# Head of each layer reordered, tensors laid out tile by tile, and the last tiles of two norms rearranged

### Which function is being tuned?

```python
proj = x @ w_in                     # u (512) | gmlp u, v (256 + 256) | pool (512) | 3 gates (3 x 1024)
y_a = ssm_branch(u)                 # complex diagonal scan of 32 groups x 64 states, GELU, GLU
y_b = gelu(gu) * (tril(W_s) @ LN(gelu(gv)) + b)          # chunks of 128 positions
y_c = (mean over the last 2/4/8/16 rows - row) @ w_pool * scale
mix = (sum_i sigmoid(gate_i) * (y_i @ w_br_i)) @ w_o
x1 = LN(alpha * x + mix)            # first norm
h = x1 @ w_up
y = causal depthwise conv of width 3 over h
x_out = LN(alpha * x1 + (gelu(y_gate) * y_val) @ w_down) # second norm
```

### What does the change do?

The inputs, the residuals and the output lie in DRAM tile by tile. Layer 0's first tile of x and first weight are loaded in four parts, and TensorE multiplies each part as it comes. The projections of tiles 3 and 4 and two REORDERs move from ahead of the slots into slots 0 and 1, with later fills shifted; VectorE's tables come in another order, and the second half of the rotation has buffers of its own and is finished after the first scan step. In the second norm the residuals of tiles 3 and 4 are loaded into rows of gb that the down projection has finished with, after the products of tile 1. In both norms the mean, variance and rsqrt of tiles 3 and 4 come earlier in the order of VectorE and ScalarE. The store of hso, the load of wglu and some other small transfers are also issued at other places.

```diff
-    xT0 = din("xT0", [128, KC, NT])
+    xq, xs0 = din("xq", [4, 128, KC, 512]), din("xs0", [128, KC, 128])
-    w_in = din("w_in", [L, 128, KC, O4])
+    w_in = din("w_in", [L, 3, 128, KC, 512])
-    res = [nc.dram_tensor(f"res{i}", [128, KC, NT], F32, kind="Internal").ap() for i in range(3)]
+    res = [(nc.dram_tensor(f"res{i}", [4, 128, KC, 512], F32, kind="Internal").ap(),
+            nc.dram_tensor(f"res_s{i}", [128, KC, 128], F32, kind="Internal").ap()) for i in range(3)]
+    def of_tile(t, i, a, b):
+        return t[0][i, :, a:b] if i < 4 else t[1][:, a:b]
...
-    pool.dma_start(out=xb[:, :, 0:512], in_=xT0[:, :, 0:512]).then_inc(d_xb[0], 16)
-    pool.dma_start(out=w_first[:], in_=w_in[0, :, :, 0:O1]).then_inc(d_wu, 16)
+    for i in range(4):
+        pool.dma_start(out=xb[:, 2 * i:2 * i + 2, 0:512], in_=xq[0, :, 2 * i:2 * i + 2]).then_inc(d_x0[i], 16)
+        pool.dma_start(out=w_first[:, 2 * i:2 * i + 2], in_=w_in[0, 0, :, 2 * i:2 * i + 2]).then_inc(d_x0[i], 16)
+    G.ok(pool.iota(iot_i[:], [[1, 128]], base=0, channel_multiplier=0))
+    load_x(1)
+    load_x(2)
...
+        rot_b = [(ry, rs2, rs3), (at("ry_b", 17408, [128, 1024]), at("rs2_b", 21504, [128, 1024]), at("rs3_b", 95744, [128, 1024]))]
...
-        fills = ((("mb", 0), ("g", 0), ("xs", 0), ("p", 0), ("p", 1), ("v", 1)),
-                 (("p", 2), ("p", 3), ("b", 0), ("w", 0), ("g", 1), ("v", 2)),
-                 (("p", 4), ("p", 5), ("p", 6), ("g", 2), ("v", 3)),
-                 (("p", 7), ("b", 1), ("p", 8), ("p", 9), ("w", 1), ("g", 3), ("v", 4)),
-                 (("ys", 0), ("p", 10), ("p", 11), ("p", 12), ("g", 4)),
-                 (("b", 2), ("p", 13), ("p", 14), ("w", 2)),
-                 (("p", 15), ("p", 16), ("b", 3), ("w", 3)),
-                 (("b", 4), ("w", 4), ("l", 0)))
+        fills = ((("mb", 0), ("u", 3), ("u", 4), ("v", 1), ("g", 0)),
+                 (("uu", 1), ("uu", 2), ("v", 2), ("g", 1)),
+                 (("xs", 0), ("p", 0), ("p", 1), ("p", 2), ("p", 3), ("b", 0), ("w", 0), ("v", 3), ("g", 2)),
+                 (("p", 4), ("p", 5), ("p", 6), ("p", 7), ("b", 1), ("v", 4), ("g", 3)),
+                 (("ys", 0), ("w", 1), ("p", 8), ("p", 9), ("p", 10), ("g", 4)),
+                 (("p", 11), ("b", 2), ("w", 2), ("p", 12)),
+                 (("p", 13), ("p", 14), ("p", 15), ("b", 3)),
+                 (("p", 16), ("w", 3), ("b", 4), ("w", 4), ("l", 0)))
...
+            def first_up():
+                b = [free("u", 0, cc) for cc in range(4)]
+                for k in range(KC):
+                    if k % 2 == 0:
+                        pe.wait_ge(d_x0[k // 2], 32)
+                    for cc in range(4):
+                        i = pe.matmul(b[cc], w_u[:, k, cc * 128:cc * 128 + 128], xb[:, k, 0:512], start=k == 0, stop=k == KC - 1)
+                        if k == KC - 1:
+                            i.then_inc(ring_full, 1)
...
-            pe.wait_ge(d_wu, 16 * (l + 1))
-            UP(0)
+            if l == 0:
+                first_up()
+            else:
+                pe.wait_ge(d_wu, 16)
+                UP(0)
             UP(1)
+            KP()
             UP(2)
             REORDER(0)
-            KP()
-            UP(3)
             XTR()
             X(0)
-            UP(4)
-            REORDER(1)
-            REORDER(2)
             pe.wait_ge(d_wg, 16 * (l + 1))
             VP(0)
...
# ScalarE, act_branches
+            u_evict(0)
+            u_evict(1)
             rotation(0)
-            u_evict(0)
-            rotation(1)
-            u_evict(1)
             u_evict(2)
             uu_evict(0)
-            u_evict(3)
             xt_evict()
-            u_evict(4)
+            rotation(1)
             magu_fill(0)
             magu_fill(1)
-            t_order()
-            uu_evict(1)
-            uu_evict(2)
             gelus_v(0)
+            t_order(0)
...
# VectorE, dve_branches
+            table_part(CA[:, 0], wide(C_r), over_c(up_r), wide(C_i), over_c(up_i), ALU.subtract, CA_done)
+            table_part(CA[:, 1], wide(C_r), over_c(up_i), wide(C_i), over_c(up_r), "neg", CA_done)
             rot_angles(0)
-            table_part(CA[:, 0], wide(C_r), over_c(up_r), wide(C_i), over_c(up_i), ALU.subtract, CA_done)
+            table_part(XT[:, 0], wide(bb[:, 0]), over_c(rev_r), wide(bb[:, 1]), over_c(rev_i), ALU.subtract, XT_done)
+            k_rows()
             rot_finish(0)
+            table_part(XT[:, 1], wide(bb[:, 1]), over_c(rev_r), wide(bb[:, 0]), over_c(rev_i), ALU.add, XT_done)
             rot_angles(1)
-            table_part(CA[:, 1], wide(C_r), over_c(up_i), wide(C_i), over_c(up_r), "neg", CA_done)
-            table_part(XT[:, 0], wide(bb[:, 0]), over_c(rev_r), wide(bb[:, 1]), over_c(rev_i), ALU.subtract, XT_done)
-            rot_finish(1)
-            k_rows()
-            table_part(XT[:, 1], wide(bb[:, 1]), over_c(rev_r), wide(bb[:, 0]), over_c(rev_i), ALU.add, XT_done)
...
                 S(n)
+                if n == 0:
+                    rot_finish(1)
...
# first_norm: act_norm, then dve_norm
+                squares(4, 0)
+                finish(2, 1)
+                squares(4, 1)
+                take_mean(3)
+                squares(4, 2)
+                squares(4, 3)
+                rsqrt(3)
+                finish(2, 2)
+                finish(2, 3)
+                take_mean(4)
+                finish(3, 0)
+                rsqrt(4)
...
+                variance(3)
                 for k in range(4, 8):
                     scale(2, k)
-                variance(3)
-                for k in range(8):
+                scale(3, 0)
+                scale(3, 1)
+                variance(4)
+                for k in range(2, 8):
                     scale(3, k)
-                variance(4)
...
# norm_units, then norm: sp_norm, act_norm, dve_norm
+            gbf = at("gbf", 0, [128, NPAIR, 1088])
             for u in range(20):
+                if u > 11:
+                    i, q = u // 4, u % 4
+                    buf = gbf[:, 8 + 2 * q:10 + 2 * q, 0:512] if i == 3 else gbf[:, 16:18, 128 * q:128 * q + 128]
+                    tab.append((buf, (d_xt, 128 * (l + 1)), (d_st, 128 * (l + 1)), None))
+                    continue
...
-                    waiting = waiting[6:]
+                    waiting = waiting[6:12]
                 for u in range(20):
                     put(u)
+                    if u == 3:
+                        sp.wait_ge(prod_full, 40 * m + 16)
+                        for v in range(12, 20):
+                            load(v)
...
+                squares(4, 0)
+                take_mean(3)
+                rsqrt(3)
+                for q in range(1, 4):
+                    squares(4, q)
+                finish(3, 0)
+                take_mean(4)
+                finish(3, 1)
+                finish(3, 2)
                 rsqrt(4)
+                finish(3, 3)
...
+                for dc in range(lead):
+                    add(4, dc)
+                variance(3)
+                scale(3, 0)
+                for dc in range(lead, 8):
+                    add(4, dc)
+                scale(3, 1)
+                scale(3, 2)
                 variance(4)
+                scale(3, 3)
                 for q in range(4):
                     scale(4, q)
```

More of the change, by code:

```diff
@@ L136, in _build @@
     bandm = din("bandm", [128, NBAND])
-    yT = dout("yT", [128, KC, NT])
+    yq, yq_s = dout("yq", [4, 128, KC, 512]), dout("yq_s", [128, KC, 128])
     o_ssm_p = dout("o_ssm_p", [L, 128, 2, 16])
@@ L206, in _build @@
     loads_of = {}
+    d_xt, d_st = nc.alloc_semaphore("d_xt"), nc.alloc_semaphore("d_st")
     d_const, out_done = nc.alloc_semaphore("d_const"), nc.alloc_semaphore("out_done")
-    d_xb = [pool_sem(f"d_xb{i}") for i in range(5)]
+    d_xb = [None] + [pool_sem(f"d_xb{i}") for i in range(1, 5)]
     shuf_done = nc.alloc_semaphore("shuf_done")
@@ L219, in _build, with load_x @@
     d_wu, d_wg, d_wp, d_wl, d_wt, d_band = [pool_sem(nm) for nm in ("d_wu", "d_wg", "d_wp", "d_wl", "d_wt", "d_band")]
+    d_wglu = pool_sem("d_wglu")
+    d_x0 = [pool_sem(f"d_x0{i}") for i in range(4)]
     sp.dma_start(out=spm[0][:], in_=smallp[0]).then_inc(d_const, 16)
     sp.dma_start(out=spm[1][:], in_=smallp[1]).then_inc(d_const, 16)
-    pool.dma_start(out=xb[:, :, 0:512], in_=xT0[:, :, 0:512]).then_inc(d_xb[0], 16)
-    pool.dma_start(out=w_first[:], in_=w_in[0, :, :, 0:O1]).then_inc(d_wu, 16)
+    def load_x(i):
+        c0, n = TILES[i]
+        pool.dma_start(out=xb[:, :, c0:c0 + n], in_=of_tile((xq, xs0), i, 0, KC)).then_inc(d_xb[i], 16)
+    for i in range(4):
[4 more added lines that the diff above has]
+    load_x(2)
     V.ok(dve.memset(ones_bf[:], 1.0))
+    dve.wait_ge(*G.newest)
+    V.ok(dve.tensor_copy(iot[:], iot_i[:]))
     pool.wait_ge(*V.newest)
@@ L234, in _build @@
         G.ok(pool.affine_select(rows, rows, [[128, 2], [1, 136]], ALU.is_equal, 0.0, base=-7, channel_multiplier=-8), shuf_done)
```

(124 more changed lines are left out.)

35 lines of the change are left out of this document (11 added, 24 removed).

### What did one profiled run look like?

How to read it: one execution, slowest core, us unless ns; L and a number is a source line. 1 busy time by engine, 2 the same in 40 slices (tenths; PEclk the granted TensorE clock), 3 DMA queues, 4 the chain that set the end, 5 groups by cost and what they waited for, 6 DMA issues and landing times. The chain is left out here.

```text
span 2314.9 us, 36548 instructions; the slowest of 8 cores (2300.8 to 2314.9 us)
## 1 busy us (share of the span) xinstructions
PE 2044.8 (88%) x12416; PEld 1005.8 (43%) x12416; DVE 1526.7 (66%) x2324; ACT 1008.4 (44%) x1629; POOL 171.8 (7%) x221
## 2 busy tenths in 40 slices
PE   4788899999799999899457888999996999998994
PEld 2454344444344444444324543544443444444443
DVE  7487544447799999534464874544477999994344
ACT  4444333337555555243434443322374555551443
POOL 2001000002200000000110010000021000000000
PEclk9798999999799999999777989999998999999997
DMA  9314463122244321122353143531322443211223
GB/s 164 78 29 104 82 121 58 39 83 91 85 77 78 69 42 32 57 64 82 109 94 66 29 115 71 121 58 39 101 82 75 79 77 69 42 32 57 73 82 101
DMA packets 129313, 173.95 MB, mean 75 GB/s; under 512 B 44366, under 2 KB 81454, under 8 KB 126796
## 3 DMA queue, kind: packets, MB, share of 16 engines
q0 software_dynamic: 25232, 70.46, 18.3%
q1 hardware_dynamic: 103900, 101.17, 14.4%
HBM read 192.45 MB, written 50.06 MB: 105 GB/s over the span
## 5 line engine op out<-in xcount | busy, mean ns | idle before, releaser
L1816 PE MATMUL ps<-xb,wup 128*128 128x512 bf16 x2816 | 633.4, 383 | 34.4 <-DVE y L1902 18.0
L1816 PEld LDWEIGHTS ps<-xb,wup 128*128 128x128 bf16 x2816 | 272.9, 99 | 374.9 <-issue 70.5
L1902 DVE SCALAR_TENSOR_TENSOR y<-ps,spm,y 128x1023 f32<-128x1023 f32 (+1 forms) x352 | 426.5, 1274 | 13.2 <-ACT y L1853 12.9
L1940 PE MATMUL ps<-gb,wdn 128*128 128x512 bf16 (+1 forms) x1760 | 329.8, 350 | 13.2 <-DVE y L1902 13.2
L1315 ACT ACTIVATE th<-ps,halfb 128x512 f32<-128x512 f32 (+1 forms) x240 | 149.6, 623 | 371.1 <-PE ps L1290 368.0
L1290 PE MATMUL ps<-xb,wm 128*128 128x512 bf16 (+1 forms) x1440 | 293.5, 347 | 0.0
L1940 PEld LDWEIGHTS ps<-gb,wdn 128*128 128x128 bf16 x1760 | 158.8, 98 | 183.6 <-issue 19.6
L1327 DVE SCALAR_TENSOR_TENSOR mA<-th,ps 128x512 f32<-128x512 f32 (+1 forms) x160 | 97.3, 608 | 172.4 <-PE ps L1302 165.9
L1853 ACT ACTIVATE y<-ps,spm 128x1024 f32<-128x1024 f32 x176 | 210.5, 1217 | 0.0
L1290 PEld LDWEIGHTS ps<-xb,wm 128*128 128x128 bf16 x1440 | 130.3, 98 | 135.9
L1828 ACT ACTIVATE y<-y 128x1024 f32<-128x1024 f32 x88 | 92.9, 1056 | 123.6 <-DVE y L1909 123.5
(11 more groups left out here) (295 smaller groups left out, 2528.5 us busy)
## 6 DMA issues: line engine op xcount, KB each, us to landing
wup<-w_up POOLq DMA_DIRECT2D x44, 512.0 KB, 6.1
wm<-w_m POOLq DMA_DIRECT2D x12, 1088.0 KB, 10.1
res<-xh SPq DMA_DIRECT2D x24, 512.0 KB, 2.8
xy<-res SPq DMA_DIRECT2D x24, 512.0 KB, 5.7
wdn<-w_dn POOLq DMA_DIRECT2D x22, 512.0 KB, 8.1
res<-xy SPq DMA_DIRECT2D x18, 512.0 KB, 2.8
dz<-zst SPq DMA_DIRECT2D x16, 512.0 KB, 3.5
zf<-dz SPq DMA_DIRECT2D x16, 512.0 KB, 6.3
```

The costliest lines, as they stand in the source:

```text
L1816: x = pe.matmul(slot(nn)[:, 512 * hf:512 * hf + 512], w[:, k, j, :], xb[:, k, c0:c0 + 512], start=k == 0, stop=k == KC - 1)
L1902: tok[j] = V.ok(dve.scalar_tensor_tensor(y, slot(use + j)[:, 0:1024 - sh], taps(ch)[2 - sh], y, ALU.mult, ALU.add), tap_done if sh == 2 el ...
L1940: x = pe.matmul(pb, wdn[:, k, dc * 128:(dc + 1) * 128], gb[:, phys(k), c0:c0 + n], start=k == 0, stop=k == NPAIR - 1)
```

### How long did it take before?

| | before |
|---|---|
| median of 3 runs | 2315.2 us (2313.82 to 2315.45) |
| the profiled execution's own time | 2316.51 us |
| span of its slowest core (core 1) | 2314.9 us |
| spans of the eight cores | 2300.8 to 2314.9 us |
| TensorE matmuls busy | 2044.8 us, 88% |
| VectorE busy | 1526.7 us, 66% |
| ScalarE busy | 1008.4 us, 44% |
| granted TensorE clock, mean of core 1 | 0.941 |

### What was expected?

The prediction took the kernel as bound by TensorE for most of its span and by chains of waits where layers begin and end; 21 + 23 + 4 + 5 = 53 us gave 2262 us, between 2236 and 2288 us.

### Faster or slower?

Faster: a run takes 2.3% less time than it did.

The changed kernel takes 2261.9 us (median of four runs, 2259.03 to 2263.31), against 2314.5 us (2312.52 to 2315.45) for the kernel before: a ratio of 0.9772, 95% interval 0.9755 to 0.9789, or 53 us less. Two more timed runs of the changed kernel were disturbed, with one die at a lower clock throughout, and are left out of the comparison.

What follows compares the result with a forecast made beforehand.

Steps and rivals of the forecast that it cites:

- Second norm: End of the second norm in both layers: two buffer stores and reloads, 10.4 us an end, leave the path; 21 us.
- the step that counted the transfers alone: End of the second norm: only the transfers leave the path, 10.4 us; adds, sums and scalings stay.
- Branch stage: Head between first projections and slots, both layers: two thirds of TensorE's idle time, 20 us, plus 3 us for clock.
- 3 us of clock: Head of both layers, at clocks of 0.75 and 0.61: 3 us claimed for the clock.
- The rival: Slots set the scan: moved projections delay matmuls, evictions and merge weights more than norms save; about 2325 us, slower 0.04.
- First load: Start of layer 0: three quarters of the first tile multiplied during the load, 4 us; layer 1 still waits.
- First norm: Up projection's 14.9 us wait for the last variance: variance 4 comes ahead of six scalings, about 5 us back.
- Layout: Tile-wise layout in DRAM: given nothing by itself.

### Why the prediction came out right, and where it missed

The changed kernel took 2261.9 us against 2314.5 us, 53 us less. The main cause is the order of work and the buffers at three places where TensorE waited for other engines or for transfers: putting one back alone cost 27 us for the branch stage, 24 us for the second norm and 12 us for the first norm. Putting the DRAM layout back alone cost nothing (2261.1 us). The prediction, 2262 us between 2236 and 2288 us, had the right places and nearly the right sum. That the sum is met so closely is luck: the first norm brought about twice its forecast, the split first load brought nothing, and the parts put back one by one add up to more than the whole.

**Second norm, 21 us forecast.** It was to come from two stores and two reloads of residual buffers that stood on the chain, 3.02 + 2.19 + 2.78 + 2.42 = 10.4 us for each of the two layers. Putting the norm back cost 24 us (2285.6 us), and the same four transfers came back on the chain of waits, 13.1 us at the end of layer 1. With the early loads kept and only the order and the one set of buffers of mean, variance and rsqrt put back, the kernel took 2270.7 us. So about 15 us are the early loads and about 9 us the order; in the stages from the down projection on alone they are 17.4 and 5.4 us. The new order on the old ring of buffers was not tried. So the total was right, but the step that counted the transfers alone was not: it left out the order. With the early loads kept, the old order made TensorE wait 11.1 us for tile 4's squares behind tile 3's scalings at the end of layer 1, against 3.5 us with the new order.

**Branch stage, 23 us forecast.** It was two thirds of TensorE's idle time between the first projections and the slots (15.8 and 13.6 us), and 3 us of clock. Putting the branch stage back cost 27 us (2288.6 us), 23.5 us of it in the two branch stages. The mechanism holds: VectorE's work there is the same (149.6 us before and 150.3 us after in layer 1), the waits for the reordered projection U fell from 26.7 to 13.6 us, and the scan begins earlier. These are TensorE's matmuls of U with the table Tt in layer 1, eight in each step of the scan, before and after (count, shortest, median and longest in ns, first and last start):

```profile
L543 PE MATMUL ps<-U,Tt x64: 216/219/314, 1262.4 to 1378.1; 128*128 128x128 bf16 x64
L573 PE MATMUL ps<-U,Tt x64: 216/229/315, 1203.7 to 1331.2; 128*128 128x128 bf16 x64
```

The stage begins at 1180.0 us before and at 1153.2 us after. So the first of them comes 82.4 us into the stage before and 50.5 us after, 32 us earlier, the last one 20 us earlier (198.1 and 178.0 us), and the merge 13.5 us earlier. The rival, that the moved projections would delay the slots and the merge weights behind them and give 2325 us, was right in its first part: from the first to the last of these matmuls it takes 127.5 us instead of 115.7 us. The earlier start outweighs that. At the end of the two branch stages nothing was gained. Before, TensorE waited 16.7 us for the first merge weights and 4.0 us for sg, ScalarE's gate of the GLU; after, it waits 9.0 us for zb, the GLU's input from GpSimd, and 12.6 us for sg. The 3 us of clock did not show: with the branch stage put back TensorE's matmuls in the two stages were busy 339.6 us, as in the changed kernel, and only its idle time grew, from 98.1 to 121.5 us.

Where TensorE idled, its clock was low. It was granted 0.61 of full speed, a mix of its 1.2 and 2.4 GHz levels, in the 30 us of layer 1's head in which it was busy 16.37 us, and 0.941 over the whole span; after the change the mean is 0.950. Of the 54.7 us between the two spans, 38.6 us are less idle time of TensorE and 16.1 us less time in the same 12416 matmuls. No run changed the clock without changing an order of work, so what the clock brought by itself is not known. The Trainium skill ("TensorE: Matmul & The Clock Gate", "What's actually happening") says that activity releases the throttle; that the stretch in which TensorE was busy for little more than half had the lower clock agrees with it.

**First load, 4 us forecast.** Three quarters of the first tile's matmuls were to hide behind the load. They did, but it gave nothing: the last part landed at 30.6 us, where the load left whole had landed at 25.2 us, and the second tile's x landed later too, so the second projection ended at 47.2 us, against 41.4 us with the load left whole. Left whole, the kernel took 2259.2 us. That is 3 us less, with overlapping intervals; a gain of 4 us from the split is ruled out.

**First norm, 5 us forecast.** This term was mis-sized: with the first norm alone put back the kernel took 2273.9 us, 12 us more. The two up stages were 10.7 us longer and the stages of w_o ahead of them 2.2 us shorter, so 8.5 us of it lie there. The forecast held that moving tile 4's variance ahead of six scalings helps TensorE's wait of 14.9 us little, since those scalings still precede the convolution on VectorE. But the gain was on VectorE itself. The timeline before the change, in layer 0, at the variances and first scalings of tiles 3 and 4:

```profile
594.48 1.23 DVE L1516 TENSOR_TENSOR xh<-xh,mean 128x1024 f32<-128x1024 f32 x1 [1.61 <-ACT rstd L1465]
...
609.41 0.97 DVE L164 TENSOR_TENSOR rstd<-mean 128x128 f32<-128x128 f32 x1 [2.01 <-ACT mean L1461]
...
610.92 5.94 PE L1816 MATMUL ps<-xb,wup 128*128 128x512 bf16 x16 [6.95 <-DVE rstd L172]
...
611.75 0.42 DVE L1516 TENSOR_TENSOR xs<-xs,mean 128x256 f32<-128x256 f32 x1 [0.98 <-ACT rstd L1465]
...
617.65 9.61 DVE L1902 SCALAR_TENSOR_TENSOR y<-ps,spm,y 128x1023 f32<-128x1023 f32 x8 [2.24 <-ACT y L1853]
...
621.46 16.15 PE L1816 MATMUL ps<-xb,wup 128*128 128x512 bf16 x64 [4.60 <-DVE y L1902]
```

and after the change:

```profile
582.89 7.08 PE L1913 MATMUL ps<-xb,wup 128*128 128x512 bf16 x32
...
586.13 1.22 DVE L1581 TENSOR_TENSOR xh<-xh,mean 128x1024 f32<-128x1024 f32 x1
...
595.68 0.41 DVE L1581 TENSOR_TENSOR xs<-xs,mean 128x256 f32<-128x256 f32 x1
...
602.29 9.61 DVE L1999 SCALAR_TENSOR_TENSOR y<-ps,spm,y 128x1023 f32<-128x1023 f32 x8 [2.23 <-ACT y L1950]
...
606.10 15.62 PE L1913 MATMUL ps<-xb,wup 128*128 128x512 bf16 x64 [16.13 <-DVE y L1999]
```

Before, VectorE stood idle 1.61, 2.01 and 0.98 us there for ScalarE's mean and rsqrt; now the scalings follow each other without these gaps. From TensorE's first up matmul to VectorE's first convolution it took 617.65 - 585.84 = 31.8 us before and 602.29 - 575.10 = 27.2 us after. The difference, 4.6 us, is the sum of the three gaps. TensorE's waits do not show it. Until it went on behind the first convolution they were 0.5, 4.2, 6.9 and 4.6 us, 16.3 us together, before, and 0.5 and 16.1 us, 16.7 us together, after; over the whole up stage of layer 0 TensorE was idle for 26.5 us both times. What shrank in its rows is the time of the same matmuls (335.3 to 329.8 us in that stage): sixteen of them took 5.9 us after a wait before, and thirty-two without a wait took 7.1 us after. These slower matmuls did not set the time in this stretch, since TensorE waited another 4.6 us for VectorE behind them.

**Layout, nothing forecast.** This is right. With it put back there are 129409 packets instead of 108033, the core's transfers in the first 30 us ran at 155 instead of 152 GB/s, and the kernel took 2261.1 us. A row of 512 f32 values was already 2 KB in one piece. The Trainium skill ("DMA: Bandwidth & Descriptors", Specifications) gives 512 B as the least transfer for line rate; that the longer pieces brought nothing agrees with it.

**What stays open.** The three parts put back cost 63 us together, the whole change brought 53 us. Counted in the touched stages alone they cost 23.5 + 22.8 + 8.5 = 54.8 us, against 54.7 us between the profiled spans. That these agree so well is in part chance, as the end of layer 1 took 214.8 us with the second norm put back and 211.0 us in the kernel before. The rest of the 63 us lies in stages whose code was the same, above all the branch stages, which vary by up to 6 us between such kernels; why they do was not tried. Nor was it tried which of the branch stage's parts (the moved projections, the order of the tables, the second set of rotation buffers, the small transfers) brings how much.

### What carries over to other kernels?

Look for the places where a stage ends on a small chain over several engines, and move the next tile's mean, variance and rsqrt ahead of the present tile's long scalings, so that the engine that ends the stage never stands idle for them. Memory that an earlier stage has finished with can take the last tiles' inputs early, and removes a store and a load from the end. Price such a change by the idle time of the engine that ends the stage, not by the wait of the busiest engine. In the up stage TensorE's idle time was 26.5 us before and after, and its longest wait grew from 6.9 to 16.1 us, while the stage became 5.5 us shorter. And expect a wait that has gone to come back in part under another name, as the wait for the merge weights did here.

### What was unexpected in the hardware's behaviour?

Splitting the first load of x and weight into four pairs of transfers brought the first matmul forward from 25.2 to 16.4 us. But the last pair of it landed at 30.6 us, and the following tile's x only at 37.5 us, where the whole load let both tiles' 64 matmuls run from 25.2 to 41.4 us without a wait. The split did not make the transfers faster: in the first 30 us the core's transfers ran at 152 GB/s with it and at 165 GB/s with the whole load, and the 16 DMA engines were already busy, with a mean share of 0.97 and 0.99. So the parts landed one after another, and only the first ones early.
